# Attention scores of two heads issued together, their query-key products alternating between the halves of the array's rows

### What is the reference?

```python
# group B: indexer-selected attention, one key for all heads, ALiBi
s = jnp.einsum('bqhd,bqkd->bqhk', qb, k_sel).astype(F32) * (B_HEAD_DIM ** -0.5)
s = s - slopes[None, None, :, None] * dist[:, :, None, :]
s = jnp.where(sel_ok[:, :, None, :], s, -jnp.inf)
pr = jax.nn.softmax(s, axis=-1)
...
# group C: band attention with a learned relative bias
s = jnp.einsum('bqhd,bkhd->bhqk', qc, kc).astype(F32) * (C_HEAD_DIM ** -0.5) + bias[None]
s = jnp.where(ok[None, None], s, -jnp.inf)
pr = jax.nn.softmax(s, axis=-1)
```

### Which lines change?

The scores of an even head and of the next one are issued in the even head's step: the bias products of both, then the four query-key products, alternating between rows 0 to 63 and 64 to 127. An odd head's step issues no scores. The wait ahead of the scores is for the exponential of the head just before the pair (`at_exp, i`), where each head used to wait for the one two before it (`i - 1`). The code of VectorE and ScalarE stays as it is.

```diff
-                if h < HEADS:
+                if h < HEADS and h % 2 == 0:
                     i = g * HEADS + h
-                    if i >= 2:
-                        pe.wait_ge(at_exp, i - 1)
-                    elif i == 0:
+                    if i:
+                        pe.wait_ge(at_exp, i)
+                    else:
                         pe.wait_ge(ix_act, 8)
                         pe.wait_ge(late_in, 16)
                         pe.wait_ge(bias_in, 16)
                     if g == 1 and h == 0:
                         pe.wait_ge(sel_done, 2)
-                    o, rh, kk = M[h % 2], rows[h % 2], (0 if g == 1 else h // 2)
-                    if g == 1:
-                        mm(o[:, 0:384], IDB, SEL[:, :], start=True)
-                        mm(o[:, 0:384], cb("slope", i=h), cb("dist", 384))
-                    else:
-                        mm(o[:, 0:384], IDB, cb("band", 384), start=True)
-                        mm(o[:, 0:128], BIA[:, h, 0:128], FLIP)
-                        mm(o[:, 128:256], BIA[:, h, 128:256], FLIP)
-                        mm(o[:, 256:384], BIA[:, h, 0:128], FLIP)
-                    mm(o[:, 0:128], q_[rh, h // 2, 0:128], k_[rh, kk, 0:128])
-                    mm(o[:, 128:384], q_[rh, h // 2, 128:256], k_[rh, kk, 0:256], stop=True).then_inc(at_s, 1)
+                    for j in range(2):
+                        o = M[j]
+                        if g == 1:
+                            mm(o[:, 0:384], IDB, SEL[:, :], start=True)
+                            mm(o[:, 0:384], cb("slope", i=h + j), cb("dist", 384))
+                        else:
+                            mm(o[:, 0:384], IDB, cb("band", 384), start=True)
+                            mm(o[:, 0:128], BIA[:, h + j, 0:128], FLIP)
+                            mm(o[:, 128:256], BIA[:, h + j, 128:256], FLIP)
+                            mm(o[:, 256:384], BIA[:, h + j, 0:128], FLIP)
+                    kk = 0 if g == 1 else h // 2
+                    for j in range(2):
+                        mm(M[j][:, 0:128], q_[rows[j], h // 2, 0:128], k_[rows[j], kk, 0:128])
+                    for j in range(2):
+                        mm(M[j][:, 128:384], q_[rows[j], h // 2, 128:256], k_[rows[j], kk, 0:256], stop=True)\
+                            .then_inc(at_s, 1)
```

### What does the profiler show before the change?

The page is one execution under the profiler, slowest core; times in us unless marked ns, Lnnn a source line. Parts: engine busy times, 40 slices in busy tenths (PEclk is TensorE's granted clock), DMA queues, the critical chain, the costliest instruction groups (busy, mean ns, idle before and its releaser), DMA issues.

```text
span 1387.6 us, 20251 instructions
## 1 busy us (share of the span) xinstructions
PE 1310.5 (94%) x7449; PEld 1133.3 (82%) x7449; DVE 983.9 (71%) x1273; ACT 564.8 (41%) x789; POOL 120.5 (9%) x208
## 2 busy tenths in 40 slices
PE   1988989999998999998999999999999999999996
PEld 1877888989787677787888888888888888888885
DVE  5677588887879878567788898756666566645456
ACT  1000533342433435444645455544545454333332
POOL 4332111101101110000001000000000000000000
PEclk9898999999999999999999999999999999999999
DMA  9999876757567665753788887666666657765653
GB/s 354 385 384 385 295 251 212 245 171 240 173 207 266 218 215 183 263 192 93 224 264 288 292 274 246 184 192 189 183 190 181 196 171 252 256 194 192 192 196 107
DMA packets 143199, 318.96 MB, mean 230 GB/s; under 512 B 12223, under 2 KB 19745, under 8 KB 142241
## 3 DMA queue, kind: packets, MB, share of 16 engines
q1 hardware_dynamic: 114672, 213.23, 47.7%
q0 software_dynamic: 28464, 104.89, 22.0%
HBM read 315.98 MB, written 2.10 MB: 229 GB/s over the span
## 4 chain that ended last, share of the span: by engine, by line
PE 77%; DVE 12%; DMA 7%; issue 2%; ACT 2%; POOL 0%; DVEq 0%; POOLq 0%; ACTq 0%
PE M L1506 43%; PE G L1506 33%; DMA MODA<-in_w_mod_dram 6%; DVE ACC L899 4%; DVE WLO L880 2%; DMA MODR<-in_w_mod_dram 1%; ACT WHI L542 1%; PE M L1683 1%; DVE SC L1174 0%; PE M L1789 0%; DVE SM L1172 0%; DVE SM L1186 0%; PE M L1924 0%; DVE X L1283 0%; POOL MODR L476 0%
## 5 line engine op out<-in xcount | busy, mean ns | idle before, releaser
L880 DVE TENSOR_TENSOR WLO<-RAW,WHI 128x1024 fp32r<-128x1024 f32 x180 | 218.9, 1222 | 150.8 <-ACT WHI L542 149.6
L1506 PE MATMUL G<-HH,WHI 128*128 128x512 f32 (+2 forms) x1376 | 310.1, 346 | 0.4 <-ACT WHI L542 0.4
L884 DVE TENSOR_TENSOR WLO<-RAW,WHI 128x1024 fp32r<-128x1024 f32 x174 | 212.1, 1222 | 112.3 <-ACT WHI L548 112.2
L542 ACT ACTIVATE WHI<-RAW 128x1024 fp32r<-128x1024 f32 x180 | 189.5, 1059 | 197.7 <-PE M L1506 126.8
L1506 PEld LDWEIGHTS G<-HH,WHI 128*128 128x128 f32 (+1 forms) x1376 | 231.7, 190 | 27.2 <-issue 3.7
L548 ACT ACTIVATE WHI<-RAW 128x1024 fp32r<-128x1024 f32 x174 | 183.3, 1057 | 164.8 <-PE G L1506 94.0
L1506 PE MATMUL G<-HH,WLO 128*128 128x256 f32 (+1 forms) x1040 | 193.9, 283 | 0.0
L1506 PE MATMUL M<-HH,WHI 128*128 128x512 f32 x704 | 176.3, 392 | 0.0
L1506 PEld LDWEIGHTS G<-HH,WLO 128*128 128x128 f32 (+1 forms) x1040 | 160.1, 190 | 6.9
L899 DVE SCALAR_TENSOR_TENSOR ACC<-MODR,SM,ACC 128x1024 f32<-128x1024 f32 x118 | 150.7, 1278 | 14.0 <-DMA MODR<-in_w_mod_dram 11.8
L1506 PE MATMUL G<-WHI,HH 128*128 128x512 f32 x448 | 150.9, 402 | 0.0
(11 more groups left out here) (299 smaller groups left out, 1456.0 us busy)
## 6 DMA issues: line engine op xcount, KB each, us to landing
RAW<-in_w_up_dram SPq DMA_DIRECT2D x176, 512.0 KB, 4.5
MODR<-in_w_mod_dram POOLq DMA_DIRECT2D x160, 512.0 KB, 5.3
RAW<-in_w_in_dram SPq DMA_DIRECT2D x88, 512.0 KB, 5.6
RAW<-in_w_down_dram SPq DMA_DIRECT2D x88, 512.0 KB, 4.4
MODA<-in_w_mod_dram POOLq DMA_DIRECT2D x32, 512.0 KB, 13.7
RAW<-in_w_out_dram SPq DMA_DIRECT2D x32, 512.0 KB, 4.5
X<-in_x_dram SPq DMA_DIRECT2D x2, 1024.0 KB, 8.2
XR<-in_x_dram POOLq DMA_DIRECT2D x2, 1024.0 KB, 6.2
```

The costliest lines, as they stand in the source:

```text
L542: act.activation(split_weights(n)[0], RAW[:, s, :, :], ACT.Copy).then_inc(hi_done, 1)
L880: dve.tensor_tensor(low, RAW[:, s, :, :], high.bitcast(f32), ALU.subtract).then_inc(lo_done, 1)
L884: dve.tensor_tensor(WLO[:, s, :, :], RAW[:, s, :, :], WHI[:, s, :, :].bitcast(f32), ALU.subtract).then_inc(lo_done, 1)
L1506: return pe.matmul(out_, l, r, start=start, stop=stop, skip_group_check=True)
```

### What were the times without the change?

| what | value |
|---|---|
| median of three runs | 1390.85 us (1386.14 to 1393.17) |
| span of the profiled execution | 1387.6 us |
| PE busy | 1310.5 us, 94% |
| PEld (weight load) busy | 1133.3 us, 82% |
| DVE busy | 983.9 us, 71% |
| ACT busy | 564.8 us, 41% |
| chain that ended last | PE 77%, DVE 12%, DMA 7% |

### What was predicted before the run?

The prediction took VectorE to bound the attention from 434 to 470 us and TensorE from 470 to 505 us. Gain 3.8 us minus 1.2 us made 2.6 us less: 1388.5 us, 8 times in 10 between 1382 and 1396.

### Faster or slower?

The kernel needs nearly the same time, 0.3% more.

The changed kernel takes 1393.42 us (median of ten runs, 1390.07 to 1395.90); the kernel before, timed beside it, takes 1389.45 us (ten runs, 1386.14 to 1393.17). The ratio is 1.003, with a 95% interval of 1.0018 to 1.0043: the change costs about 4 us (2.5 to 6.0 by the interval).

The account below looks back on a forecast made before the run.

Parts of the forecast that it names:

- What bounds the stage: Attention stage: VectorE bounds 434 to 470 us, TensorE 470 to 505 us, so a shorter score block pays only in the second.
- The gain on the query-key products: Score block of a head pair: 1.70 us falls to 0.76 us by alternating halves; 0.94 us a pair, 3.8 us for four.
- The price of the shorter slack: Even head's transposes, second stretch: 2.44 us of slack against 2.0 us for the exponential; 0.3 us a pair, 1.2 us lost.
- The way to the other side: First stretch: scores wait for the previous odd head's exponential, VectorE runs dry about 2 us a pair, four pairs; about 1396 us.

### Why was the prediction wrong?

The forecast was 1388.5 us, 2.6 us faster (taken from the 1390.85 us that it started with, the sum gives 1388.25); the kernel became 4 us slower.

**What bounds the stage: right in the main, but the gain was not confined to group B.** VectorE was taken to bound group C and TensorE group B, so that a shorter score block would pay in group B alone. With the odd head's maximum and exponential moved into the even step, an undisturbed pair of group B dropped from 7.46 to 6.44 us, and the first three pairs of group C took 26.08 us (26.95 before), with VectorE the bound. But in that execution TensorE came from the first scores of group C to those of group B in 39.93 us, against 43.80 before, and from there to the end of the stage in 33.77 us, against 32.88. So the 3.0 us that the stage gained were won ahead of group B's first scores, not behind them; VectorE still had work of group C then, and TensorE waited 2.22 us for it in group B's first pair.

**The gain on the query-key products: right, the block a little too large.** 0.94 us a pair was forecast. The products of a pair took 1.70 us as two separate blocks and take 0.85 us together, 0.85 us less; over the eight pairs TensorE's work in the stage fell by 6.8 us. (The undisturbed pair got 1.02 us shorter; the starts just ahead of the odd head's block and just behind it were 0.09 and 0.06 us wider apart than elsewhere, and that goes with the block.) The reason given, the alternation, was wrong: with the two heads issued together but not alternating, the block takes 0.86 us as well. The Trainium skill ("TensorEngine Tiling (Array Packing)", Key Properties) says that tiles on different rows work independently of one another; the trace agrees, with eight records in 0.93 us where four took 0.92.

**The price of the shorter slack: the step that failed.** The prediction set 2.44 us of slack for the even head's exponential against 2.0 us and took 0.3 us for each of the four pairs of group B, 1.2 us in all, and it counted group C as unchanged. That looked at the wrong exponential. The new scores wait for that of the odd head, which comes a whole step of VectorE and ScalarE later: behind the even exponential, the copy of the transposes, a 1.06 us split on ScalarE and a 1.23 us split on VectorE, and in group C also behind the search of the best keys. With the next pair's scores behind it the chain is closed, at 7.41 us a pair in group B, whatever TensorE saves. The scores of six of the eight pairs wait, 0.80 to 2.35 us each, 8.3 us in all.

**The way to the other side: named, but too small a place for it.** The prediction did say that the pair waits for the odd exponential and that VectorE then runs dry for about 2 us a pair, at about 1396 us, but for group C only and as the less likely case. It was the main course. In group C the scores of three pairs wait 2.35, 1.02 and 1.56 us, and VectorE is busy 32.38 us of the 36 from 434 to 470 us, where it was busy 34.75; group B had the wait too, with 1.75, 0.80 and 0.80 us ahead of three pairs.

**The main cause, shown.** The scores of a pair wait for the exponential of the odd head before them, 8.3 us in all, and that takes back more than the 6.8 us of work that TensorE is spared in the stage. With TensorE's program left as the change made it, and only the odd maximum and exponential taken in the even step, no score waits for an exponential, and the kernel takes 1385.51 us, 3.6 us less than the one before (ratio 0.998, 0.9968 to 0.9993), where the change alone takes 4.0 us more (1.003, 1.0018 to 1.0043). The stricter wait without the joint issue costs 2.2 us by itself (0.3 to 4.0).

**What stays open.** How the 4 us divide between group B and group C in a typical execution: the one profiled shows 2.2 us, 0.8 up to the first scores of group B and 1.4 behind them, with a fall of the clock inside group C that the kernel before has at its end. And whether the clock has a part in the other executions: the granted clock is 0.9785 in the mean of the ten runs of the changed kernel and 0.9805 in that of 23 runs of the kernel before, but those were timed with the experiments, and no run separates the two.

### What carries over to other kernels?

Issuing two pieces of work together moves the wait of the second to the first: before doing it, list what stands ahead of the later one's result in the program of every engine it passes, and follow the chain round until it comes back to the first engine. If that loop is as long as the period, as it was here (7.41 us against 7.46), little of what one engine saves will show; reorder the consumers in the same change, so that both results come off as soon as both inputs are there. Moving work "out of the way" can open the next loop, as the splits did here, so move the piece that the loop needs, and leave its neighbours where their own chain wants them.

### What was not expected of the hardware?

Products of 64 rows in the two halves of the array ran at once in either order: eight records took 0.93 us alternating and 0.93 us with each half's four in a row, where four records of one half took 0.92 us. It is enough that they are queued side by side.

TensorE's granted clock fell once in the attention of the changed kernel, to 0.59 from 440 to 443 us, after an idle time of 2.35 us; in the kernel before it fell to 0.53 from 470 to 473 us, after one of 2.15 us. Yet an idle time of 2.24 us in the changed kernel, ending at 469.13 us, brought no fall: from 470 to 505 us the clock is 1.00. With the odd head's maximum and exponential moved up, one of 2.46 us, ending at 433.55 us, brought none either: from 434 to 470 us the clock is 1.00. So the length of one gap did not decide it in these runs.
